# Fetching token rows by DMA in both expert layers of a two-block model, and skipping unused places

## The chip, the cores and the metric

The kernel runs on one core of one Trainium2 chip. The metric is the device time of one execution, in microseconds (us); lower is better. A difference is told as a difference of medians of such executions.

## The reference

The model is two blocks of two layers each over 512 tokens of 1024 features, batch 1. The second block puts 16 meta tokens ahead (528 tokens), and each of its layers ends with a mixture of 32 experts, of which each token uses two. Only this part matters here:

```python
def hier_moe(h, w_grp, b_grp, w_rt, b_rt, w_up, w_down):
    ...
    expert = (g_idx * EXPERTS_PER_GROUP + e_idx).reshape(-1)      # two experts of one group per token
    order = jnp.argsort(expert)
    ...
    x_pad = jnp.zeros((rows, dm), h.dtype).at[dest].set(xt[tok])  # tokens sorted by expert
    ...
    def expert_block(args):
        xb, e = args
        a, u = jnp.split(xb @ w_up[e], 2, axis=-1)                # 1024 -> 2 x 512
        return (jax.nn.silu(a) * u) @ w_down[e]                   # 512 -> 1024
    ...
    y = y_pad.reshape(rows, dm)[dest] * w_sorted[:, None].astype(h.dtype)
    return jnp.zeros_like(xt).at[tok].add(y).reshape(bsz, length, dm)
```

Everything is in 32-bit floats. One expert's weights are 4 MiB (up) and 2 MiB (down). The first expert layer works on all 528 tokens (T = 5 tiles: 16 meta tokens and four tiles of 128), the second only on the 512 that are returned (T = 4 tiles).

## The kernel before

The kernel is one program for five engines, ordered by hand with semaphores. The two expert layers are written by the same functions (`stage_route` and `stage_experts`, driven by `ExpertLayer`), with `layer` 0 or 1. By the profile the first lies from about 1170 to 1680 us, the second from about 2056 us to the end.

**Routing.** `stage_route` normalizes the rows into `keep` (ScalarE, L3909, one signal `scaled` per tile), computes the router's logits, ranks and slots (VectorE), and fills tables: how many rows each expert has, and `used_rows`, which places of an expert's 64-row block are used. An unused place holds the number `SKIPPED` = 8192. `overflow` (L4048 to L4086) is the last part on VectorE; its result is the list of experts with more than 64 rows.

**The expert loop.** Experts run in 16 pairs, 64 places each, 128 places for a pair. TensorE does, for each expert, `tensor_up` (L4180, in two halves, since the weights come in two transfers), a transposition of the gated hidden rows (`tensor_hidden`, L4185) and `tensor_down` (L4192). Between these it prepares the token rows of the next pair in one of two ways:
- `pick` (L4158): a matmul of each of the 8 column blocks of `keep` with a 0/1 matrix over T tiles, 8 x T matmul calls for a pair (each call stands as two instructions in the trace).
- fetching, in `fetching_pair`, only where `fetches` is true, for pairs 1, 4, 7, 10, 13: `number_rows` (L4164) multiplies the 0/1 matrix with a column of row numbers, VectorE moves the 128 numbers to SBUF (L4548), GpSimd issues one indirect DMA (L4480) that brings the rows from the DRAM copy `x_rows` into `fetched_rows`, and TensorE turns them with 8 transpositions (`turn_rows`, L4169).

For fetching, SyncE writes the rows to `x_rows` at the layer's start (L3831, one transfer per tile, after `scaled`), behind the first weight loads (`first_rest`). GpSimd waits for all of these writes ahead of its first store.

**Weights.** SyncE issues the weight loads in a fixed order, up halves of expert e, then down of expert e - 1. An up half is issued when TensorE has used the same half of expert e - 3 (L3683), a down when expert e - 2 is done (L3686): three up buffers, two down buffers. All transfers, those of GpSimd too, run on the core's 16 DMA engines.

**Results.** VectorE copies each expert's result out of PSUM, and GpSimd stores its rows by an indirect DMA (`store`, L4228), whose bound on the row number leaves out the unused places. At the end the rows are gathered back (L4490).

## Time and profile before

| | us |
|---|---|
| median of 3 runs | 2556.58 |
| lowest and highest of them | 2555.43, 2558.81 |
| profiled execution | 2562.04 |
| its span, first to last instruction | 2560.0 |
| TensorE busy | 2438.2 (95%) |
| VectorE, ScalarE, GpSimd busy | 1081.8, 631.6, 641.6 |

The page of the profile lists busy time by engine, the span in 40 slices (64 us each) with the DMA rate in each, and the chain of work that ended last. A busy TensorE is not one at its peak, since matmuls are pipelined, and the share of 95% says little by itself: the DMA rate per slice has to be read beside it. "PEclk" is the granted TensorE clock, 1.00 for the full one.

### The profile page before, as it was taken

Reading aid. Unit: us, or ns where it says so; the run is one execution under the profiler, and the core shown is the slowest. Engines: PE = TensorE matmul, PEld = TensorE weight load, DVE = VectorE, ACT = ScalarE, POOL = GpSimd, SP = SyncE. Lnnn points to the kernel's source line nnn. Section 1 sums busy time; section 2 is a strip of 40 time slices with the busy share of each in tenths; the row PEclk is TensorE's granted clock in tenths of the full one; section 3 lists DMA queues with packets and bytes.
Section 4 is the critical chain, followed back from the end, with each engine's and each line's share of the span. In section 5 each row is a group of like instructions: output and inputs, shape, how many; then the busy total and the mean of one; then the engine's idle time right before and its main releaser. Section 6 shows DMA issues by size and latency. Waiting matters only on the chain. (4 is left out here: it accounts for less than half of the span.)

```text
span 2560.0 us, 38209 instructions
## 1 busy us (share of the span) xinstructions
PE 2438.2 (95%) x15334; PEld 1350.1 (53%) x15334; DVE 1081.8 (42%) x2131; ACT 631.6 (25%) x1461; POOL 641.6 (25%) x753
## 2 busy tenths in 40 slices
PE   8998989999999999999999999989999999999998
PEld 5554446856644444546445445458556454545543
DVE  4636544574254554755221122164667551111113
ACT  2217113342312222812010000032455120100100
POOL 1734344462134231430100000120355200000001
PEclk9999999999999999999999999999999999999999
DMA  5521022110211312155999999951111469999998
GB/s 194 192 96 59 34 95 67 57 34 3 91 37 58 101 66 71 47 217 230 394 425 425 426 426 426 411 199 66 35 35 35 167 269 424 425 426 426 427 425 355
DMA packets 119467, 537.28 MB, mean 210 GB/s; under 512 B 24734, under 2 KB 41118, under 8 KB 86560
## 3 DMA queue, kind: packets, MB, share of 16 engines
q1 hardware_dynamic: 111440, 516.23, 50.4%
q0 software_dynamic: 7888, 19.14, 2.0%
q8 instruction: 94, 1.54, 0.2%
q14 instruction: 45, 0.37, 0.0%
HBM read 509.89 MB, written 33.06 MB: 212 GB/s over the span
## 5 line engine op out<-in xcount | busy, mean ns | idle before, releaser
L4180 PE MATMUL psum<-arena,hidden_T 128*64 128x512 f32 x1376 | 303.0, 592 | 0.0
L4192 PE MATMUL psum<-weight_ring,hidden_T 128*64 128x512 f32 x1024 | 239.6, 611 | 18.4 <-DMA weight_ring<-in_moe_w_down 17.5
L4158 PEld LDWEIGHTS psum<-hidden_T,arena 128*128 128x128 f32 x1832 | 212.4, 192 | 40.6 <-issue 40.6
L4158 PE MATMUL psum<-hidden_T,arena 128*128 128x128 f32 x1832 | 226.3, 278 | 0.0
L4180 PEld LDWEIGHTS psum<-arena,hidden_T 128*64 128x64 f32 x1376 | 100.6, 137 | 193.2 <-issue 193.1
L4438 ACT ACTIVATE hidden_T<-psum 128x256 f32<-128x256 f32 x64 | 24.6, 384 | 702.3 <-PE psum L4180 702.3
L4180 PE MATMUL psum<-weight_ring,hidden_T 128*64 128x512 f32 x672 | 149.2, 594 | 0.0
L4192 PEld LDWEIGHTS psum<-weight_ring,hidden_T 128*64 128x64 f32 x1024 | 71.1, 140 | 143.6 <-issue 134.4
L4174 DVE TENSOR_TENSOR hidden_T<-psum,norm_gains 128x512 f32<-128x512 f32 x64 | 43.8, 691 | 242.3 <-PE psum L4180 153.0
L4228 POOL DMA_INDIRECT expert_rows_out<-hidden_T,small x30 | 29.8, 992 | 457.1 <-DVE hidden_T L4540 403.5
L4228 POOL DMA_INDIRECT expert_rows_out<-arena,small x30 | 29.8, 994 | 386.8 <-DVE arena L4540 345.5
L4937 PE MATMUL psum<-weight_ring,hidden_T 128*128 128x512 f32 (+1 forms) x320 | 125.3, 520 | 0.3 <-DVE arena L5293 0.3
L407 POOL TENSOR_TENSOR arena<-arena,constants 128x1 f32<-128x1 f32 (+6 forms) x90 | 100.7, 1119 | 7.5
L403 POOL TENSOR_SCALAR arena<-arena 128x1 f32<-128x1 f32 (+6 forms) x90 | 31.4, 349 | 263.0 <-DVE arena L3330 78.4
L4180 PEld LDWEIGHTS psum<-weight_ring,hidden_T 128*64 128x64 f32 x672 | 47.7, 137 | 90.3 <-issue 90.1
L5131 POOL TENSOR_TENSOR weight_ring<-arena 128x256 f32<-128x256 f32 x56 | 41.7, 745 | 182.0 <-PE psum L4985 103.8
L4526 DVE TENSOR_TENSOR hidden_T<-hidden_T,psum 128x256 f32<-128x256 f32 x50 | 20.8, 415 | 151.8 <-ACT hidden_T L4438 151.7
L4540 DVE COPY hidden_T<-psum 128x512 f32<-128x512 f32 x25 | 17.3, 692 | 146.3 <-PE psum L4192 146.3
L4937 PEld LDWEIGHTS psum<-weight_ring,hidden_T 128*128 128x128 f32 x320 | 55.9, 192 | 32.5 <-issue 28.9
L620 DVE TENSOR_TENSOR hidden<-hidden,psum 128x512 f32<-128x512 f32 x48 | 32.1, 683 | 95.1 <-PE psum L515 95.1
L515 PE MATMUL psum<-arena 128*128 128x512 f32 x160 | 70.5, 594 | 1.8 <-DVE hidden L620 1.8
L3110 PE MATMUL psum<-weight_ring,arena 128*128 128x512 f32 x144 | 66.2, 606 | 0.6 <-DVE arena L3323 0.6
(675 smaller groups left out, 4429.3 us busy)
## 6 DMA issues: line engine op xcount, KB each, us to landing
arena<-in_moe_w_up SPq DMA_DIRECT2D x86, 2048.0 KB, 22.9
weight_ring<-in_moe_w_down SPq DMA_DIRECT2D x64, 2048.0 KB, 21.3
weight_ring<-in_moe_w_up SPq DMA_DIRECT2D x42, 2048.0 KB, 21.9
weight_ring<-in_hg_w_in SPq DMA_DIRECT2D x8, 2048.0 KB, 10.3
weight_ring<-in_ev_w_in SPq DMA_DIRECT2D x8, 1536.0 KB, 9.4
weight_ring<-in_fox_w_in SPq DMA_DIRECT2D x6, 2048.0 KB, 8.9
weight_ring<-in_od_w_in SPq DMA_DIRECT2D x5, 2048.0 KB, 8.0
weight_ring<-in_ple_w_gate SPq DMA_DIRECT2D x4, 2048.0 KB, 9.9
```

The lines of the kernel that those rows point to most:

```text
L403: g.nc.gpsimd.tensor_scalar(out, sums, scale, EPS, ALU.mult, ALU.add).then_inc(*chain.up())
L407: g.nc.gpsimd.tensor_tensor(out, out, power, ALU.pow).then_inc(*done.up())
L515: last = nc.tensor.matmul(where[n](p), a[:, k, :], b[:, k, :], start=k == 0 and n in (1, 5, 6), stop=k == 3, skip_group_check=n in (2, 3, ...
L620: nc.vector.tensor_tensor(dst, dst, where[n](p), ALU.add).then_inc(*added.up())
L3110: last = nc.tensor.matmul(where[n](p), left[:, k, :], moving, start=k == 0 and n in (1, 5, 6), stop=k == 3, skip_group_check=n in (2, 3, 4 ...
L4158: last = nc.tensor.matmul(g.psum[:, c // 4, (c % 4) * P:(c % 4 + 1) * P], keep[:, i, c * P:(c + 1) * P], row[:, i, :], start=i == 0, stop= ...
L4174: return nc.vector.tensor_tensor(xT[:, a, :, :], g.psum[:, a, :].rearrange("p (k r) -> p k r", k=4), gain[:, 4 * a:4 * a + 4].unsqueeze(2) ...
L4180: last = nc.tensor.matmul(g.psum[64 * q:64 * q + 64, 2 + n, :].rearrange("p (s c) -> p s c", s=2), xT[:, k // 4, k % 4, ROWS * n:ROWS * n ...
L4192: last = nc.tensor.matmul(g.psum[64 * q:64 * q + 64, 6 + n, :], aT[:, k % 2, 64 * (k // 2):64 * (k // 2) + 64], down[b][:, k, 512 * q:512 ...
L4228: return nc.gpsimd.indirect_dma_start(out=halves, out_offset=bass.IndirectOffsetOnAxis(ap=used_rows[:, e:e + 1], axis=0), in_=y[e % 2], in ...
L4937: last = mm(bank(u % 2)[:, 0:cols], g.hT[:, k, a:a + n], w[:, k, at % 512:at % 512 + cols], **flags)
L5131: op(dv[:, :, 0, :], mid, bv[:, :, 0, :], ALU.subtract).then_inc(*subbed.up())
```

## The change

`fetches` becomes true for both layers, so the second layer too writes its rows to DRAM (4 transfers of 512 KB), and its pairs 1, 4, 7, 10 and 13 run `fetching_pair`. Row numbers are offset by -8192 in the constant table, and VectorE adds 8192 as it moves them, so that a place that no row matches gets 8192 and not 0; the indirect DMA gets a bound of T x 128 - 1 on the row number and leaves out numbers above it. Since such places are no longer written, `fetched_rows` is zeroed once per layer by a memset on VectorE at the end of `overflow`. The semaphore of the fetches gets a base, since it is now used twice.

```diff
-    c["row_numbers"] = i[:, None] + P * np.arange(len(TILES))[None, :]
+    c["row_numbers"] = i[:, None] + P * np.arange(len(TILES))[None, :] - SKIPPED
...
-        self.fetches = not layer
+        self.fetches = True
...
         v.tensor_copy(over, ovf).then_inc(*chain.up())
+        if fetches:
+            dve.wait_ge(*chain.last())
+            v.memset(fetched_rows, 0.0).then_inc(*chain.up())
         dve.wait_ge(*chain.last())
...
-    fetched = g.sem("expert_rows_fetched") if fetches else None
+    fetched = g.sig("expert_rows_fetched") if fetches else None
...
-                pe.wait_ge(fetched, 16 * i + 16)
+                pe.wait_ge(fetched.sem, 16 * i + (fetched.base + 16))
...
-                                                 in_offset=bass.IndirectOffsetOnAxis(ap=xg_rows, axis=0)).then_inc(fetched, 16)
+                                                 in_offset=bass.IndirectOffsetOnAxis(ap=xg_rows, axis=0),
+                                                 bounds_check=T * P - 1, oob_is_err=False).then_inc(fetched.sem, 16)
...
-                nc.vector.tensor_copy(xg_rows, g.psum[:, 5, 0:1]).then_inc(numbers_placed.sem, 1)
+                nc.vector.tensor_scalar(xg_rows, g.psum[:, 5, 0:1], float(SKIPPED), None, ALU.add).then_inc(numbers_placed.sem, 1)
...
     if fetches:
         numbered.count = numbers_placed.count = 5
+        fetched.count = 80
```

## Rows read from the trace of the kernel before

**Rows 1.** The page, slices: the DMA rate in 40 equal slices of the span.
```profile
GB/s 194 192 96 59 34 95 67 57 34 3 91 37 58 101 66 71 47 217 230 394 425 425 426 426 426 411 199 66 35 35 35 167 269 424 425 426 426 427 425 355
```

**Rows 2.** Busy time by stretch: both expert loops, then the second layer's start.
```profile
core 0: us, PE busy (x) PEld busy (x) DVE busy (x) ACT busy (x) POOL busy (x), PEclk, DMA share, GB/s
1254.00:1614.00 360.00, 345.52 (x1914) 167.69 (x1912) 72.83 (x127) 33.83 (x60) 29.09 (x29) 0.98 1.01 425
2104.00:2519.00 415.00, 410.71 (x2342) 208.58 (x2340) 77.10 (x140) 40.24 (x72) 27.26 (x28) 1.00 1.01 426
...
2078.00:2088.00 10.00, 10.00 (x77) 7.59 (x77) 8.02 (x25) 0.00 (x0) 0.00 (x0) 1.00 0.02 7
```

**Rows 3.** The chain that ended last, second layer: start us, us, what.
```profile
2113.56 6.87 PE psum L4180 x32
...
2128.00 6.87 PE psum L4180 x32
...
2427.92 3.67 PE psum L4192 x16
...
2458.32 3.67 PE psum L4192 x16
...
2488.77 3.67 PE psum L4192 x16
...
2518.93 3.65 PE psum L4192 x16
```

**Rows 4.** Timeline of PE, first layer: fetching pair 7, the waits of 10, 13.
```profile
1403.78 7.04 PE L4180 MATMUL psum<-arena,hidden_T 128*64 128x512 f32 x32
...
1423.74 1.09 PE L4169 MATMUL psum<-constants,arena 128*128 128x128 f32 x8 [0.38 <-DMA arena<-expert_rows_in,small]
1430.49 5.40 PE L4192 MATMUL psum<-weight_ring,hidden_T 128*64 128x512 f32 x16 [5.65 <-DMA weight_ring<-in_moe_w_down]
1435.70 7.05 PE L4180 MATMUL psum<-arena,hidden_T 128*64 128x512 f32 x32
...
1521.96 5.74 PE L4192 MATMUL psum<-weight_ring,hidden_T 128*64 128x512 f32 x16 [3.78 <-DMA weight_ring<-in_moe_w_down]
...
1613.73 5.93 PE L4192 MATMUL psum<-weight_ring,hidden_T 128*64 128x512 f32 x16 [3.78 <-DMA weight_ring<-in_moe_w_down]
```

**Rows 5.** Busy time by stretch, just after the wait in pair 7.
```profile
1432.00:1434.00 2.00, 2.00 (x8) 0.60 (x6) 0.00 (x0) 0.00 (x0) 0.00 (x0) 0.50 0.98 418
```

**Rows 6.** DMA queues, 1241 to 1253 us (first fetch): packets, MB, share.
```profile
q0 software_dynamic: 151, 0.52, 10.7%
```

**Rows 7.** DMA queues, 1213 to 1660 us, then 2100 to 2530 us.
```profile
q0 software_dynamic: 3120, 6.70, 3.9%
...
q0 software_dynamic: 2377, 3.92, 2.4%
```

**Rows 8.** Timeline of SP's weight loads: first layer's pair 1, second layer's start.
```profile
1251.87 0.38 SPq L3686 DMA_DIRECT2D weight_ring<-in_moe_w_down  x1
...
2088.34 3.73 SPq L3683 DMA_DIRECT2D arena<-in_moe_w_up  x2
```

**Rows 9.** DMA issues at 2120 us and 1251.87 us: KB, us to landing.
```profile
weight_ring<-in_moe_w_up SPq DMA_DIRECT2D x1, 2048.0 KB, 13.0
...
weight_ring<-in_moe_w_down SPq DMA_DIRECT2D x1, 2048.0 KB, 7.7
```

**Rows 10.** Timelines of DVE, ACT and PE at the second layer's start.
```profile
2056.92 0.48 DVE L3954 MEMSET arena<- 32x512 f32 x1 [0.16 <-issue]
...
2091.75 0.18 DVE L4086 CAST arena<-arena 128x17 int32<-128x17 f32 x1
2092.09 0.42 DVE L4526 TENSOR_TENSOR hidden_T<-hidden_T,psum 128x256 f32<-128x256 f32 x1 [0.16 <-ACT hidden_T L4438]
...
2067.62 2.14 ACT L3909 ACTIVATE arena<-hidden,arena 128x1024 f32<-128x1024 f32 x1
...
2093.37 0.38 PE L4185 MATMUL psum<-constants,hidden_T 128*128 128x128 f32 x2
```

## The prediction, made before the result was known

> **What bounds the kernel now.** I read the DMA rate per slice first. It is 425 to 427 GB/s in two stretches and below 270 elsewhere [rows 1]: these two are the expert loops. Stretch by stretch the 16 DMA engines are busy all the time there, share 1.01, in the first layer and in the second [rows 2]. A TensorE that is 96 to 99% busy beside a full DMA needs a second look: which of the two would wait if the other were faster?
>
> The chain of waits answers for the second layer. Early on, TensorE takes 2128.00 - 2113.56 = 14.44 us for an expert, one after the other without a wait [rows 3]. Late in the loop the chain goes through loads of down weights, and the second experts of successive pairs start their down matmul 30.4, 30.45 and 30.16 us apart [rows 3]: 15.2 us an expert, where TensorE needs 14.44. So the weights come slower than TensorE works; it lives on the buffers filled ahead, and then waits. **The second loop is bound by the DMA stream, not by TensorE**, from its first load on; TensorE's near full busy share hides this.
>
> In the first layer TensorE waits for a down load at the end of fetching pairs 7, 10 and 13, by 5.65, 3.78 and 3.78 us [rows 4]. After the last of these it waits for no weights again, so what starts at 1613.73 us carries the rest of that layer with it.
>
> What counts is therefore bytes in the stream and gaps in it, up to the last load that TensorE waits for: at 1613.7 us in the first layer, at 2518.8 us in the second. TensorE's own savings count only after those points.
>
> **What the change removes and adds: the TensorE side.** A fetching pair takes 1430.49 - 5.65 - 1403.78 = 21.06 us to the start of its second down matmul, plus 3.6 for that: 24.7, with a 0.38 us wait for rows inside [rows 4]. A plain pair of the second layer takes 28.9 (2 x 14.44). So 4.2 us are taken from TensorE five times, 21 us in all. Nearly all of it turns into longer waits for down weights, as in the first layer. I count 0.
>
> **The fetches in the second layer.** One full fetch is 128 rows, 0.52 MB, and takes 10.7% of 12 us on all 16 engines: 1.28 us, or 10.0 ns a row [rows 6]. How many places are used can be read from the stores, which already skip. In the first layer the software queue moves 6.70 MB in the loop; less 5 fetches of 0.524 MB, that is 4.08 MB over 30 stores, 33 rows of 4 KB an expert; in the second, 3.92 MB over 30 stores, 32 rows [rows 7]. A pair thus uses 64 of its 128 places in the second layer, and 66 in the first. Five fetches of 64 rows add 5 x 0.64 = **+3.2 us** of stream, all ahead of the last wait. Bounds: if a skipped place costs as much as a fetched one, 5 x 1.28 = 6.4. From below: three pairs with one fetch take 1521.96 - 1430.49 = 91.5 and 91.8 us in the first layer, three without take 91.0 in the second [rows 3, 4], so a full fetch may cost only 0.6, and half of it 0.3: 1.5 for five. I take 3.2, as it is the engines' own time.
>
> **The skipped places in the first layer.** 62 unused places at 10 ns save 0.62 us a fetch. The first fetch saves nothing: after it the stream runs dry anyway (next part). The other four lie ahead of 1613.7 us: **-2.5 us**; 0 if skipping is not cheaper, -3.1 if all five count.
>
> **A gap in the stream at the second layer's first fetching pair.** In a fetching pair TensorE does both ups before the first down, so SP, whose loads stand in a fixed order, holds the next down load, and the up loads behind it, until then. In the first layer it is issued 19.4 us after pair 1 starts (at 1251.87), and lands 7.7 us later [rows 8, 9]. Pair 1 of the second layer starts at 2113.4, its numbering is 0.2 us shorter with four tiles, so the load goes out at 2132.6 and lands at 2140.3. The load ahead of it, issued at 2120.6, lands at 2133.6 [rows 9], with the fetch beside it at 2134.3, and 2 MiB at 426 GB/s are 4.9 us: without a gap it would land at 2139.2. Gap **+1.1 us**, bounds 0 and 2. Later fetching pairs find a queue that is full: the first layer's whole loop past 1254 us shows share 1.01 with four fetching pairs in it [rows 2]. The loads now come earlier than TensorE's pace asked for, which gives back about 0.4 us of small holes up to 2140 us: **-0.4**.
>
> **The clock after the wait.** After each long wait in the first layer the down matmuls take 5.40, 5.74 and 5.93 us [rows 4] where 3.67 is usual [rows 3], at a granted clock of 0.50, the 1.2 GHz level [rows 5]; before the wait it was full. In the second layer each cycle of three pairs asks 91.0 + 0.6 us of the stream and 2 x 28.9 + 24.7 = 82.5 of TensorE, so waits of 6 to 8 us will appear at pairs 7, 10 and 13, where the clock of before was full, 1.00 over the whole loop [rows 2]. Only the last matters. After pair 13's second down weights have landed, TensorE now needs about 5.6 us until the next pair and 25.3 to its second down (28.9 - 3.6): 31.0 with the 0.14 us between landing and start; before it was 30.3. **+0.7 us**, bounds 0 (no half clock) and 1.1. The Trainium skill ("TensorE: Matmul & The Clock Gate", Part 1) says it the other way round: the array's default is the throttled clock, and activity lifts it. By that rule it is the change's gain on TensorE that buys slow matmuls; the trace agrees, with 0.50 after a wait of 5.65 us. A longer stay at 0.50 is a rival below.
>
> **What is hidden.** The 4 writes to `x_rows` are 2.1 MB, 4.9 us. Their last input is ready at 2069.8 [rows 10], the loads queued ahead end at 2078, and then the DMA is idle until the next load at 2088.34 [rows 2, 8]: they end near 2083, 5 us to spare. On SP they stand behind `first_rest` and ahead of a load that waits until 2088 anyway; GpSimd's first store, which waits for them, follows the first expert's down matmul, which ends near 2099 (14.44 us ahead of 2113.56). Uncovered, they would cost up to 4.9. The memset of 1024 columns is put at 1.0 us, twice the 0.48 of one with 512 [rows 10]. It runs from about 2092.0 on VectorE, and the gating queued behind it moves from 2092.09 to 2093.0; it ends at 2093.4, TensorE wants it at 2093.37 [rows 10]: **+0.1**, once in each layer counted as nothing more, at most 1.0 each. Adding 8192 while the numbers are moved, and the issue on GpSimd, of whose time the loop takes 27 of 415 us [rows 2], cost nothing. A fetch that lands late makes TensorE wait about 0.4 us [rows 4], inside the longer wait that follows.
>
> **Sum.** Second layer +3.2 + 1.1 - 0.4 + 0.7 = +4.6; first layer -2.5; memsets +0.1: **+2.2 us**. Against the profiled execution, 2562.0 + 2.2 = 2564.2; this execution stands 5.4 us above the median of the three, so on the median I predict 2558.8. With the bounds of the fetch price: cheap fetches (0.6) give 1.5 + 1.1 - 0.4 + 0.7 - 1.2 + 0.1 = +1.8; skipping that saves nothing gives 6.4 + 1.4 + 0.1 = +7.9.
>
> **Rivals.** (a) *Skipping doesn't cheapen a fetch*: if places left out keep their turn on the engines, the time is +7.9: 2564.5, slower. For it: the queue counts 2377 packets for 30 stores, 79 each, where 32 rows are used of 64 places [rows 7], so a place left out seems to keep a packet. Against it: the stores' share follows their bytes (2.4% of 430 us is 10.3 us for 3.92 MB, 2.6 us per MB, and 2.5 for a full fetch) [rows 6, 7]. Chance 0.10. (b) *TensorE's 21 us come through*, if the stream is not the bound: 2556.6 - 21 = 2536, faster. It needs weights that wait for TensorE at 2519 us, where TensorE waits for them [rows 3]. 0.05. (c) *The writes to `x_rows` collide with the weights*: +4.9 on top, 2563.7, slower. It decides if they end after 2088. 0.06. (d) *The half clock lasts*, after pair 13, through the next up matmuls too: they take 6.9 us [rows 3], at half clock another 6.9 past the last wait, 2565.7, slower. It decides if the longer waits of the second layer let the clock come back later; in the first layer's rows the up matmuls after the slow down are back at 7.05 us [rows 4]. 0.04. The rule of the Trainium skill named above bears on this rival, and no run here shows it. (e) *The first layer gains more than the second loses*, if the gap and the slow matmul stay out and all five first-layer fetches count: 3.2 - 0.4 - 3.1 = -0.3, 2556.3, within my range. 0.16. The forecast itself: 0.59.
>
> **How the numbers follow.** A difference of 0.2%, 5.1 us, is about what a measurement of this kernel can tell from no change. The forecast and (e) lie within it; (a), (c) and (d) above it, (b) below it. Within: 0.75. Slower: 0.20. Faster: 0.05. The three runs of before spread by 3.4 us, so the range goes from 2553.0 to 2565.0, which leaves out (b), (d) and the ends of the others.
>
> **What would show it.** In the second loop: DMA share still 1.01, about 1.3 MB more in the software queue; first-layer loop, about 1.3 MB less. Waits of 6 to 8 us ahead of L4192 in the second layer's late fetching pairs, with clock 0.50. The last waited down load lands about 4 us later after the layer's start; the first layer's last wait ends about 2.5 us earlier. The forecast is wrong if the fetches' queue takes as much time for half the bytes, if the DMA share falls below 1 in either loop, or if the up load at 2088 is pushed back.

## The result, and the profile after

| | before | after |
|---|---|---|
| median, us | 2556.54 (6 runs) | 2565.75 (6 runs) |
| lowest and highest | 2554.45, 2558.81 | 2561.91, 2568.77 |
| profiled execution, its span | 2562.04, 2560.0 | 2566.78, 2564.9 |

The ratio of the times is 1.0039, 95% interval 1.0026 to 1.0051: the change costs some 9 us (6.6 to 13). The forecast was 2558.8, within the 5.1 us that it took for no difference; 2565.75 lies 0.75 us above the end of its range. The prediction was wrong.

Times at the same place of two executions are shifted against each other, so all stretches below start at a layer's first up matmul. A "second down matmul" of a pair is the down matmul of its second expert. "The stretch" of a layer is the time from there to the start of the second down matmul of pair 13, the last one that waits long. These are the first up matmuls on TensorE's timeline, before and then after, first layer and second layer (start us, us, engine, line, what).

```profile
1201.76 7.09 PE L4180 MATMUL psum<-weight_ring,hidden_T 128*64 128x512 f32 x32
2084.46 7.09 PE L4180 MATMUL psum<-arena,hidden_T 128*64 128x512 f32 x32
```
```profile
1202.71 7.09 PE L4183 MATMUL psum<-weight_ring,hidden_T 128*64 128x512 f32 x32
2081.43 7.09 PE L4183 MATMUL psum<-arena,hidden_T 128*64 128x512 f32 x32
```

TensorE's timeline of after: the second down matmuls that wait, of pairs 7, 10 and 13 in the first layer, of pairs 4, 7, 10 and 13 in the second, then that of pair 14, and the tail.

```profile
1431.14 5.48 PE L4195 MATMUL psum<-weight_ring,hidden_T 128*64 128x512 f32 x16 [4.66 <-DMA weight_ring<-in_moe_w_down]
1521.92 6.17 PE L4195 MATMUL psum<-weight_ring,hidden_T 128*64 128x512 f32 x16 [3.65 <-DMA weight_ring<-in_moe_w_down]
1613.51 6.45 PE L4195 MATMUL psum<-weight_ring,hidden_T 128*64 128x512 f32 x16 [3.32 <-DMA weight_ring<-in_moe_w_down]
...
2215.39 5.35 PE L4195 MATMUL psum<-weight_ring,hidden_T 128*64 128x512 f32 x16 [2.83 <-DMA weight_ring<-in_moe_w_down]
2306.83 6.24 PE L4195 MATMUL psum<-weight_ring,hidden_T 128*64 128x512 f32 x16 [5.78 <-DMA weight_ring<-in_moe_w_down]
2399.68 5.90 PE L4195 MATMUL psum<-weight_ring,hidden_T 128*64 128x512 f32 x16 [7.08 <-DMA weight_ring<-in_moe_w_down]
2491.87 5.88 PE L4195 MATMUL psum<-weight_ring,hidden_T 128*64 128x512 f32 x16 [7.10 <-DMA weight_ring<-in_moe_w_down]
...
2522.97 3.65 PE L4195 MATMUL psum<-weight_ring,hidden_T 128*64 128x512 f32 x16
...
2546.03 3.65 PE L4195 MATMUL psum<-weight_ring,hidden_T 128*64 128x512 f32 x16 [0.47 <-ACT hidden_T L4445]
2550.49 7.14 PE L4215 MATMUL psum<-arena 64*128 64x512 f32 x32 [0.81 <-ACT arena L4461]
```

The second layer of before, pairs 13 and 14, and its tail:

```profile
2488.77 3.65 PE L4192 MATMUL psum<-weight_ring,hidden_T 128*64 128x512 f32 x16 [0.66 <-DMA weight_ring<-in_moe_w_down]
2518.93 3.65 PE L4192 MATMUL psum<-weight_ring,hidden_T 128*64 128x512 f32 x16 [0.68 <-DMA weight_ring<-in_moe_w_down]
2545.58 7.14 PE L4212 MATMUL psum<-arena 64*128 64x512 f32 x32
```

What the reader is to see: in the second layer TensorE finishes early at every fetching pair, and from pair 4 on it then stands still for weights, up to 7.10 us where it waited under 1 us before. Its saved work has turned into waiting. Against [rows 3, 4]:

- First layer, stretch: 1613.73 - 1201.76 = 411.97 before, 1613.51 - 1202.71 = 410.80 after: **-1.17 us**. The slow down matmul behind it takes 6.45 us instead of 5.93.
- Second layer, stretch: 2488.77 - 2084.46 = 404.31 before, 2491.87 - 2081.43 = 410.44 after: **+6.13 us**.
- From there to pair 14's second down matmul: 30.16 before, 31.10 after, **+0.9**.
- In the tail TensorE is idle 0.81 us ahead of L4215, where before it went on at once: **+0.8**.

To the end of TensorE's work that is -0.65 us in the first layer (there the slow matmul gives some of the gain back) and +7.95 in the second, 7.3 together. Two single executions are compared here; the medians' difference of 9.2 has 7.3 within its interval, and what lies between is not assigned. The two also differ where the change gives TensorE nothing else to do: after reaches its first expert layer 0.95 us later, and takes 3.3 us less from pair 14's second down matmul there to the second layer's first up matmul, so that the spans differ by 4.9 us only (the profiled execution of before is 5.5 us above its median, that of after 1.0).

Where the 6.1 us come from is seen in the stream. Busy time by stretch of after: both loops; ten microseconds at the first fetching pair; and right behind a long wait (engines, then granted clock, DMA share, GB/s).

```profile
core 0: us, PE busy (x) PEld busy (x) DVE busy (x) ACT busy (x) POOL busy (x), PEclk, DMA share, GB/s
1254.00:1614.00 360.00, 346.99 (x1921) 168.67 (x1921) 73.41 (x127) 34.71 (x61) 30.95 (x29) 0.98 1.01 425
2104.00:2519.00 415.00, 387.58 (x2053) 179.49 (x2051) 75.88 (x142) 39.09 (x69) 34.50 (x33) 0.96 1.00 423
...
2126.00:2136.00 10.00, 9.96 (x52) 3.82 (x50) 3.69 (x6) 2.05 (x3) 1.02 (x1) 1.00 0.79 302
...
2492.00:2494.50 2.50, 2.50 (x8) 0.73 (x10) 0.00 (x0) 0.00 (x0) 0.00 (x0) 0.50 0.97 413
```

TensorE is busy for 387.58 us of the second loop, 23 less than before [rows 2], and the loop is longer all the same. The DMA rate over it is 423 GB/s, not 426: 415 x 3 / 426 = 2.9 us of stream are missing, and nearly all of that is missing in ten microseconds. The DMA view of 2114 to 2138 us (40 slices of 0.6 us) and SyncE's loads there show how:

```profile
GB/s 410 382 410 382 416 444 444 505 437 437 437 410 437 437 437 355 410 471 485 362 375 492 451 355 300 28 27 0 191 177 314 423 423 396 382 444 430 417 547 437
```
```profile
2129.85 0.39 SPq L3686 DMA_DIRECT2D weight_ring<-in_moe_w_down  x1
2130.51 0.92 SPq L3683 DMA_DIRECT2D arena<-in_moe_w_up  x2
```

The stream runs dry at 2129 us, and SyncE issues the held down load only at 2129.85. Bytes flow at full rate again from about 2132.6. The seven slices from 300 to 314 lack 1945 GB/s x 0.6 us = 1.17 MB, 2.7 us.

The software queue over both loops, first layer (1213 to 1660 us), then second (2100 to 2530 us): packets, MB, share.

```profile
q0 software_dynamic: 3120, 5.46, 3.2%
...
q0 software_dynamic: 3040, 5.22, 3.2%
```

Against [rows 7]: 1.24 MB less in the first layer, 1.30 MB more in the second. The packets of the first layer stay at 3120, so a skipped place keeps its packet and loses its bytes.

### The profile page after: what moved, and what is told of

Its sections match the earlier page's. It is cut to its first block and busy times, and to the rows that moved or that the text cites. A ratio compares the mean times of both kernels' runs of the same rounds, so it can differ in the third digit from the quotient of the medians.

```text
span 2564.9 us, 37727 instructions
## 1 busy us (share of the span) xinstructions
PE 2419.2 (94%) x15094; PEld 1322.9 (52%) x15094; DVE 1084.4 (42%) x2138; ACT 631.6 (25%) x1461; POOL 650.7 (25%) x758
## 5 line engine op out<-in xcount | busy, mean ns | idle before, releaser
L4195 PE MATMUL psum<-weight_ring,hidden_T 128*64 128x512 f32 x1024 | 249.1, 631 | 37.8 <-DMA weight_ring<-in_moe_w_down 36.8
L4441 ACT ACTIVATE hidden_T<-psum 128x256 f32<-128x256 f32 x64 | 24.6, 384 | 686.5 <-PE psum L4183 686.5
L4161 PEld LDWEIGHTS psum<-hidden_T,arena 128*128 128x128 f32 x1512 | 175.1, 192 | 32.5 <-issue 32.5
L4161 PE MATMUL psum<-hidden_T,arena 128*128 128x128 f32 x1512 | 186.3, 278 | 0.0
L4183 PE MATMUL psum<-weight_ring,hidden_T 128*64 128x512 f32 x672 | 149.3, 594 | 0.0
L4445 ACT ACTIVATE hidden_T<-psum 128x256 f32<-128x256 f32 x64 | 24.6, 384 | 176.0 <-PE psum L4188 176.0
```

Source lines behind the costliest of these rows:

```text
L4161: last = nc.tensor.matmul(g.psum[:, c // 4, (c % 4) * P:(c % 4 + 1) * P], keep[:, i, c * P:(c + 1) * P], row[:, i, :], start=i == 0, stop= ...
L4183: last = nc.tensor.matmul(g.psum[64 * q:64 * q + 64, 2 + n, :].rearrange("p (s c) -> p s c", s=2), xT[:, k // 4, k % 4, ROWS * n:ROWS * n ...
L4195: last = nc.tensor.matmul(g.psum[64 * q:64 * q + 64, 6 + n, :], aT[:, k % 2, 64 * (k // 2):64 * (k // 2) + 64], down[b][:, k, 512 * q:512 ...
```

## The experiments

Stretches are worked out as above from each kernel's own profile, one execution each; the whole time is a median. "Ratio" is to executions of the kernel before that were measured beside it (their median in brackets); it is an estimate from all executions and not the quotient of the two medians. What each kernel is stands under the headings below.

| kernel | first layer | second layer | whole time, us | ratio, interval |
|---|---|---|---|---|
| before | 411.97 | 404.31 | 2556.54 | |
| changed | 410.80 | 410.44 | 2565.75 | 1.0039, 1.0026 to 1.0051 |
| skipping in first layer only | 411.07 | 403.27 | 2557.77 (2556.42) | 1.0007, 0.9997 to 1.0017 |
| both layers, no skipping | 412.27 | 411.51 | 2565.50 (2556.42) | 1.0031, 1.0017 to 1.0044 |
| second layer without rows | | 407.28 | 2563.07 (2556.42) | 1.0023, 1.0013 to 1.0034 |
| other order of loads | 409.02 | 408.08 | 2560.68 (2556.42) | 1.0015, 1.0005 to 1.0025 |
| half down loads, plain | | 400.82 | 2551.77 (2554.28) | 0.9986, 0.9970 to 1.0002 |
| half down loads, fetching | | 374.99 | 2530.03 (2554.28) | 0.9900, 0.9881 to 0.9918 |
| held | 411.47 | 410.53 | 2561.88 (2554.28) | 1.0027, 1.0017 to 1.0037 |
| second layer from pair 4 | 410.87 | 407.74 | 2563.42 (2554.28) | 1.0036, 1.0024 to 1.0048 |
| padded | 411.02 | 410.41 | 2564.94 (2554.75) | 1.0029, 1.0016 to 1.0042 |
| order and held | 409.09 | 408.39 | 2557.51 (2554.75) | 1.0002, 0.9991 to 1.0014 |
| first layer: order, held | 408.93 | 403.94 | 2553.07 (2554.75) | 0.9994, 0.9982 to 1.0005 |
| first layer: pairs 7, 10, 13 | 410.95 | 403.30 | 2556.66 (2554.75) | 1.0005, 0.9995 to 1.0015 |
| no rows, other order | 409.27 | 403.87 | 2555.67 (2557.02) | 1.0000, 0.9988 to 1.0011 |
| first layer: order, held, padded | 409.88 | 403.85 | 2555.54 (2557.02) | 0.9996, 0.9984 to 1.0007 |
| first layer: pairs 1, 4, 7 | 409.67 | 404.06 | 2553.03 (2557.02) | 0.9992, 0.9980 to 1.0004 |

Six of these kernels run the second layer as before, and their stretches there go from 403.27 to 404.31, 403.8 in the mean; with the other order the first layer's go from 408.93 to 409.88 in five. A difference of a stretch of less than 1 us is therefore not told by two single profiles, and 6.13 us against the one profile of before is 6.7 against the mean of the six.

### Is the second loop bound by the stream? Half of each down load

The rival is that TensorE or its hand-overs set the pace. Half of each down load of the second layer is left out, in the kernel before and in the changed one.

```diff
-        return sp.dma_start(self.down[n].rearrange("p (k j) f -> p k (j f)", j=2), self.wd[bass.ds(e, 1)].rearrange("a (k p j) f -> p (a k) (j f)", p=P, j=2))
+        kept = slice(0, 1 if self.layer else 2)
+        return sp.dma_start(self.down[n].rearrange("p (k j) f -> p k (j f)", j=2)[:, kept], self.wd[bass.ds(e, 1)].rearrange("a (k p j) f -> p (a k) (j f)", p=P, j=2)[:, kept])
```

> The kernel before, but each down load of the second layer brings only one half of its weights (the other half is left out, so the second layer's sums are not the reference's). The stream then carries 5 MiB an expert, 12.3 us at 426 GB/s, less than the 14.44 us that TensorE takes. If the second loop of before is bound by the stream, the waits for down weights go, three pairs take 6 x 14.44 = 86.6 us instead of 91.0, and from the layer's first up matmul to the second down matmul of pair 13 it takes about 404.3 - 10 = 394 or less. If TensorE or the hand-over between engines bounds it, three pairs still take 91 us.

> The changed kernel with the same half of each down load left out in the second layer, to be held against the plain one beside it. If the fetches gain nothing because the stream is the bound, then here, where it is not, TensorE's 4.2 us a fetching pair come through: up to pair 13's second down matmul five such pairs are 15 to 21 us shorter than in the plain one, and the whole time falls by that much. If the fetching pairs lose in their own hand-overs (waits for numbers, rows, memsets, bound check), the difference stays near the +6 us of the full kernels, or anywhere well under 15.

TensorE's timeline around pairs 13 and 14, plain and then fetching:

```profile
2482.94 3.65 PE L4193 MATMUL psum<-weight_ring,hidden_T 128*64 128x512 f32 x16
2497.38 3.65 PE L4193 MATMUL psum<-weight_ring,hidden_T 128*64 128x512 f32 x16
2511.81 3.65 PE L4193 MATMUL psum<-weight_ring,hidden_T 128*64 128x512 f32 x16
```
```profile
2455.85 3.60 PE L4196 MATMUL psum<-weight_ring,hidden_T 128*64 128x512 f32 x16
2460.63 3.65 PE L4196 MATMUL psum<-weight_ring,hidden_T 128*64 128x512 f32 x16
2475.06 3.65 PE L4196 MATMUL psum<-weight_ring,hidden_T 128*64 128x512 f32 x16
2489.50 3.65 PE L4196 MATMUL psum<-weight_ring,hidden_T 128*64 128x512 f32 x16
```

Without the full load no down matmul waits for weights, and experts follow each other every 14.43 us. The same change that costs 6.1 us in the full kernel now shortens the stretch by 400.82 - 374.99 = 25.8 us, 5.2 a fetching pair (predicted 4.2, counted as nothing), and the whole time by 21.7 (two executions of the fetching kernel). The fetching pair does what it is for; the stream takes it away. The plain kernel's stretch fell by 3.5 us, not by 10: before, the loop is bound by TensorE as long as the buffers last and by the stream only later, so I had put the stream's share of that loop too high. TensorE alone needs 400.82 us there and waits for the stream only from 2427.92 us on, in the profile of before.

### What the fetches' bytes, empty places and the gap cost

Skipping in the first layer alone (the second layer as before):

```diff
-        self.fetches = True
+        self.fetches = not layer
```

> The change without its second layer: only the first layer fetches, and skips unused places. Theory (the stream sets the time, by the bytes it carries and the gaps in it): the first layer, from its first up matmul to the second down matmul of pair 13, takes 412.0 us before and 410.8 in the changed kernel; it stays at 410.8 here, the second layer stays at the 404.2 us of before (first up matmul to the landing of pair 13's second down weights), and the whole time is 0.5 to 2.5 us under that of before. Rival (a skipped place costs as much as a fetched one): both layers as before, and the whole time too, within 0.5 us. Rival (the skipping itself slows the kernel, by the longer issue on GpSimd and the memset): slower than before by 1 us or more.

The stretches came as expected, within 1 us: first layer -0.9 against before, second layer -1.0, though its program is that of before. The whole time, expected 0.5 to 2.5 us below before, did not get shorter; it is the same within the interval. So skipping in the first layer brings about 1 us at most, and the loss lies in the second layer's fetches.

Both layers fetching, without the bound (all places fetched, unused ones from row 0):

```diff
-    c["row_numbers"] = i[:, None] + P * np.arange(len(TILES))[None, :] - SKIPPED
+    c["row_numbers"] = i[:, None] + P * np.arange(len(TILES))[None, :]
...
-                                                 in_offset=bass.IndirectOffsetOnAxis(ap=xg_rows, axis=0),
-                                                 bounds_check=T * P - 1, oob_is_err=False).then_inc(fetched.sem, 16)
+                                                 in_offset=bass.IndirectOffsetOnAxis(ap=xg_rows, axis=0)).then_inc(fetched.sem, 16)
...
-                nc.vector.tensor_scalar(xg_rows, g.psum[:, 5, 0:1], float(SKIPPED), None, ALU.add).then_inc(numbers_placed.sem, 1)
+                nc.vector.tensor_copy(xg_rows, g.psum[:, 5, 0:1]).then_inc(numbers_placed.sem, 1)
```

> Both layers fetch, and neither skips: unused places fetch row 0, as the first layer did before. Theory (bytes): second layer's stretch 410.3 us of the changed kernel plus 5 x 64 rows x 10.0 ns = 3.2, so 413.5; first layer back to 412.0 or a little less; the whole time 4.4 to 6 us above the changed kernel. Rival (a skipped place costs as much as a fetched one): both stretches as in the changed kernel, and the same whole time within 1 us.

The second layer is 1.07 us longer than with skipping, not 3: five times 64 unused places, 3.3 ns each. In the first layer the bound saves 412.27 - 410.80 = 1.47 us, four times 0.37. The whole time, expected 4.4 to 6 us longer, is the same with skipping and without (2565.75 and 2565.50), so the gain from skipping shows in the stretches alone. **An unused place, which reads row 0 again and again, was never worth the 10 ns that I took off for it.**

The bound set so that only row 0 would come in the second layer (the token rows of five pairs are left out there):

```diff
-                                                 bounds_check=T * P - 1, oob_is_err=False).then_inc(fetched.sem, 16)
+                                                 bounds_check=T * P - 1 if T > 4 else 0, oob_is_err=False).then_inc(fetched.sem, 16)
```

> The changed kernel with the second layer's fetches kept in every step, but with a bound of 0 on the row number, so that they move next to nothing (the second layer then computes those pairs from zeros and old rows). Theory (bytes): the 1.40 MB of the five fetches are gone, 3.3 us at 426 GB/s; but the gap at pair 1 grows by what the first fetch filled, 0.65, so the stretch to pair 13's second down weights falls from 410.3 to about 407.6, still 3.4 above before for the gap alone. Rival (places, not bytes): 410.3 as before. Rival (no gap, all of the 6.1 us is the fetches): 404.2.

3.16 us less: the rows are paid as bytes, as predicted. But 2.97 us above before remain with nothing moved.

At the first fetching pair SyncE issues the up load of expert 6 ahead of the held down load of expert 4 (the first pass of the loop is written out for it):

```diff
-            with sp.Fori(0, 4) as i:
+            for j in range(6):
+                load_up(3 + j, j % 3)
+                if not (fetches and j == 2):
+                    if fetches and j == 3:
+                        load_down(4, 0)
+                    load_down(2 + j, j % 2)
+            with sp.Fori(1, 4) as i:
```

> The changed kernel with one pair of loads in the other order, in both layers, at the first fetching pair alone: SP issues the up load of expert 6 ahead of the down load of expert 4, so that it does not stand behind a load that waits for pair 1's first down matmul. Theory (gap): the DMA rate no longer falls to 119 to 172 GB/s between 2128 and 2132 us; the second layer's stretch falls from 410.3 us by 2 to 2.8, the first layer's from 410.8 by 1 to 2, and the whole time by 3 to 4.8. Rival (the gap is refilled later, the stream is not the bound there): both stretches within 0.5 us of the changed kernel.

Busy time by stretch of this kernel, the ten microseconds that showed 302 GB/s:

```profile
2126.00:2136.00 10.00, 9.77 (x50) 3.70 (x48) 3.27 (x5) 1.67 (x2) 2.00 (x2) 1.00 1.01 426
```

The gap is gone, and 2.36 us with it; in the first layer, which always had this gap, 1.8. The whole time falls by 5.1 us. Then both of the last two edits at once, other order and no rows:

> The changed kernel with both: the second layer's fetches bounded so that only row 0 would come (the rows are left out of what it computes), and the order of loads at the first fetching pair mended. It tells the price of a fetch in which nothing is moved from that of the gap. Without rows the second layer's stretch to pair 13's second down matmul was 407.3 us, before 404.3; the order took 2.4 us off with rows. If the two add up, 404.9 us: the 3.0 us that were left without rows are 2.4 of gap and 0.6 of five empty fetches. If empty fetches cost what was predicted for used rows' share, nothing but bytes, 404.3. If the gap's price hung on the fetch's bytes, 406 or more.

403.87: less than before by 0.44, level with the 403.8 that the layer takes as before in the mean, and a microsecond less than the sum of the two. That closes the account to about 1 us. With the gap mended the rows cost 408.08 - 403.87 = 4.21 us, 0.84 a fetch; with the gap there, 3.16, since the first fetch's rows travel while the stream stands still anyway. Without rows to fill it the gap costs 407.28 - 403.87 = 3.4 us. Five empty fetches and the earlier loads together cost nothing that can be told.

The second layer fetching from pair 4 on only (pair 1 matches on TensorE):

```diff
+LATE = (0, 1)
...
+    late = LATE[layer]
...
-            with pe.Fori(0, 5) as i:
+            for low, high in ((0, late), (late, 5)):
...
+                with pe.Fori(low, high) as i:
+                    here = fetches and low >= late
...
+                        if here and j == 2:
                             fetching_pair(i)
...
-                if fetches and e % 6 == 2:
+                if fetches and e % 6 == 2 and e // 6 >= late:
...
```

> The changed kernel, but the second layer fetches in pairs 4, 7, 10 and 13 only; pair 1 matches on TensorE as before. This takes away the gap in the stream at the first fetching pair (2.85 us by the slices' rates) and one fetch of 64 rows (0.65 to 1.1). From the layer's first up matmul to pair 13's second down matmul: 410.4 - 3.5 to 4 = 406.5 to 407. If the gap costs nothing at the end, it is 409.4 to 409.8. The whole time 3 to 5 us below the changed kernel.

407.74, 2.7 us less, between the two expectations: if the first fetch's rows are nearly free, as the account above has it, what goes is the gap alone. The whole time missed what was expected, 3 to 5 us less: held against the kernel before beside each, this kernel is 9.1 us longer and the changed one 9.2. A longer idle time in the tail (1.99 us where the changed kernel has 0.81) gave 1.2 us back; the rest is not assigned.

### The slow matmul behind the wait

TensorE runs unread matmuls ahead of the late waits (`hold`; 3 in the first layer, 6 in the second, from pair 7 on).

```diff
+                hold(g, g.psum[:, 5, :], held)
                 pe.wait_ge(h_placed.sem, 2 * p + (h_placed.base + 2))
                 pe.wait_ge(dn_in[1].sem, 16 * turn_down + (dn_in[1].base + 16))
...
-            with pe.Fori(0, 5) as i:
...
+            for low, high, held in ((0, 2, 0), (2, 5, 6 if layer else 3)):
+                with pe.Fori(low, high) as i:
...
```

> The changed kernel; in fetching pairs 7, 10 and 13 TensorE runs matmuls that nobody reads (3 of 512 columns in the first layer, 6 in the second, some 0.9 us each) ahead of the wait for the second down weights, so that it doesn't stand still for long there. They fit into the waits of 3.3 and 5.8 to 7.1 us. If the slow down matmul (5.5 to 6.5 us) comes from standing still, it takes about 3.7 in those pairs and the part behind each layer's last wait gets 2.2 to 2.8 us shorter, less what TensorE had to spare there: about 1 us in the second layer, 0.5 to 2.5 in the first, 1.5 to 3.5 in the whole time. If the slow matmul comes from weights that are still arriving, it stays.

TensorE's timeline of this kernel, pairs 10 and 13 of the second layer (each unread matmul stands as two instructions):

```profile
2389.14 5.32 PE L429 MATMUL psum<-constants 128*128 128x512 f32 x12
2396.24 3.65 PE L4195 MATMUL psum<-weight_ring,hidden_T 128*64 128x512 f32 x16 [1.79 <-DMA weight_ring<-in_moe_w_down]
...
2481.12 5.32 PE L429 MATMUL psum<-constants 128*128 128x512 f32 x12
2488.45 5.35 PE L4195 MATMUL psum<-weight_ring,hidden_T 128*64 128x512 f32 x16 [2.02 <-DMA weight_ring<-in_moe_w_down]
```

In pair 10 the down matmul takes 3.65 us instead of 5.90, with weights that land as late as before; so it is the standing still, at a granted clock of 0.50 (the 1.2 GHz level) behind it, and not the weights. In pair 13 it took 5.35 us behind what was left of the wait, and only 0.4 us came back up to pair 14's second down matmul; in the first layer, where the last one took 3.65, 1.9 us. Of the six pairs with unread matmuls four came to 3.65 us; the first layer's pair 10 still took 5.18, behind a wait of 2.83. The whole time is 3.9 below the changed kernel's by the medians, 1.6 when each is held against the kernel before beside it. The Trainium skill ("TensorE: Matmul & The Clock Gate", Part 1) has activity release the throttle; the 3.65 behind the unread matmuls agrees.

Order and unread matmuls together, both layers fetching (the two edits as above):

> The changed kernel, both layers fetching, with two of its losses mended at once: the up load of expert 6 goes out ahead of the down load of expert 4 at the first fetching pair, and TensorE runs unread matmuls in the late waits. Second layer to pair 13's second down matmul 408.1 us as with the order alone, first layer 409.0, down matmuls after the waits mostly 3.65. What is left against the kernel before is the bytes of five fetches (+3.8 us) in the second layer against -2.9 and -2 in the first: whole time 2555 to 2559, no difference to the kernel before that can be told. If order and held don't add up, 2560 to 2562.

1.0002: **the change with these two repairs costs nothing that can be told, and gains nothing**. The second layer is still 4.1 us longer, the bytes of five fetches; the first layer pays for it with 2.9 us in its stretch and 3.5 up to pair 14's second down matmul.

### The idle time in the tail

Eight matmuls more at the end of the overflow loop's body, which never runs here, in both layers:

```diff
                 pe.wait_ge(tv, by_vector * j + by_vector)
+                hold(g, g.psum[:, 5, :], 8)
```

> The changed kernel with 8 more matmuls at the end of the overflow loop's body in both layers. That body runs no time on this data, so no work is added; only TensorE's code behind it lies further on. In the changed kernel TensorE stands idle 0.81 us ahead of the last to_tokens matmuls of the second layer, in the kernel before not at all. If this idle time comes from where the code lies, it changes by more than 0.3 us in one of the two layers (values from 0 to 2.4 were seen in other kernels). If it comes from the fetches, it stays near 0.8 in the second layer and 0 in the first. All else as in the changed kernel: 410.4 us to pair 13's second down matmul, whole time the same within 2 us.

TensorE's timeline of this kernel, the tail:

```profile
2546.60 3.65 PE L4195 MATMUL psum<-weight_ring,hidden_T 128*64 128x512 f32 x16 [0.47 <-ACT hidden_T L4446]
2550.19 7.14 PE L4215 MATMUL psum<-arena 64*128 64x512 f32 x32
```

The 0.81 us are gone in a program whose only difference is code that does not run. So the tail's +0.8 goes with the program's code, as far as one execution of each can tell, and not with the fetches. The trace of after put it down to ScalarE's L4461, but here the same matmuls start at 2550.19 us, ahead of that instruction's counterpart at 2550.30, so they do not need it. The same place was idle 2.44 us without skipping, 1.82 with the other order, 0 with the unread matmuls, and there 1.86 us showed in the first layer's tail. Transfers of instructions lie near these idle times in the DMA view, in kernels with and without one; that the fetch of code is what TensorE waits for is argued, not shown.

### Looking for a version that beats both

The first layer with skipping, order and unread matmuls, the second as before (the edits as above, and this one):

```diff
-        self.fetches = True
+        self.fetches = not layer
```

> The first layer fetches and skips, with the order and the unread matmuls; the second layer matches on TensorE as before. First layer to pair 13's second down matmul 409.0 us (before 412.0) and the slow down matmul of 5.9 gone; second layer as before, 404.3. The sum is -2.9 - 2 = about -5 us on the kernel before by the trace's stretches, 2551 to 2554. If what the skip-first-only kernel lost outside these stretches is lost here too (it stood 2 to 3 us above what its stretches say), 2553 to 2556.

The same with the never-run matmuls at the end of the overflow body:

```diff
                 pe.wait_ge(tv, by_vector * j + by_vector)
+                hold(g, g.psum[:, 5, :], 8)
```

> The first layer fetching with the mended order and the unread matmuls, the second layer as before, and the 8 never-run matmuls at the end of the overflow body in both layers. Without them TensorE stood idle 1.69 us ahead of to_tokens in the first layer's tail. If that is a matter of where the code lies, the idle time changes here, and if it goes away the whole time falls by 1.7 us, to about 2551.4 or 0.2% below the kernel before. If it belongs to the fetching program, it stays at 1.7 and the time near 2553.

The first layer fetching in pairs 7, 10 and 13 only, without the other order:

```diff
-        self.fetches = True
+        self.fetches = not layer
...
+LATE = (2, 0)
...
+            for low, high in ((0, late), (late, 5)):
...
+                    here = fetches and low >= late
...
```

> The second layer as before; the first layer fetches in pairs 7, 10 and 13 alone, with the bound. TensorE then needs 27 x 15.33 + 11.7 - 3 x 6.0 = 407.6 us to pair 13's second down matmul, and the stream, without the gap of the first fetching pair and two fetches, about 407: the two come out level, 407.5 to 409 with short waits and no slow down matmul after the last. Against before: -3 to -4.5 there and -2 behind it, whole time 2550 to 2554. If the stream were not what sets the first layer, fewer fetches would cost TensorE 6 us each and the time would be 5 us or more above before.

And in pairs 1, 4 and 7 only, with the other order:

```diff
-        self.fetches = True
+        self.fetches = not layer
...
+            for low, high in ((0, 3), (3, 5)):
+                with pe.Fori(low, high) as i:
+                    here = fetches and low == 0
...
+                if fetches and e % 6 == 2 and e // 6 < 3:
...
```

> The second layer as before; the first layer fetches in pairs 1, 4 and 7 alone, with the bound and the mended order, without unread matmuls. With fetches only in pairs 7, 10 and 13 the stretch stayed at 411.0: the DMA rate fell to 391 to 420 GB/s between 1300 and 1450 us, as TensorE, at 15.33 us an expert, was late to free the buffers. Here TensorE runs ahead early, so the stream should stay at 425, and two late fetches are saved: 408.9 - 2 x 0.9 = 407, TensorE's own bound 407.6, so 407.5 to 408.5, with no wait over 1 us and no slow down matmul behind it, and a whole time of 2551 to 2554. If the price of a fetch is its bytes alone wherever it stands, late fetches would have gained as well, which they didn't; if the stream falls behind here too, 411.

Fetching late missed: the stretch stays at 410.95, with a wait of 3.77 us. Fetching early, TensorE waits for no down load of pairs 10 and 13; from pair 7 on the stretch goes at its own pace, 91.99 us for three pairs, though 409.67 is 1.2 above the range that was expected. Busy time by stretch, 1300 to 1450 us, late and then early; last, of the late one, the part ahead of pair 7 and ten microseconds at it:

```profile
1300.00:1450.00 150.00, 149.49 (x855) 75.18 (x855) 29.60 (x51) 14.08 (x25) 11.37 (x11) 1.00 1.00 414
```
```profile
1300.00:1450.00 150.00, 148.11 (x828) 71.92 (x825) 30.85 (x54) 14.67 (x27) 13.96 (x13) 1.00 1.01 425
```
```profile
1300.00:1420.00 120.00, 120.00 (x697) 61.96 (x697) 22.43 (x39) 10.88 (x19) 7.78 (x8) 1.00 1.01 420
1426.00:1436.00 10.00, 9.49 (x50) 3.64 (x48) 3.13 (x6) 2.05 (x3) 1.02 (x1) 1.00 0.84 318
```

Late, the stream loses 150 x 12 / 426 = 4.2 us there, for two reasons. While TensorE does plain pairs, at 15.33 us an expert, it frees buffers more slowly than the stream could fill them: 120 x 6 / 426 = 1.7 us ahead of pair 7. And the gap, which the expectation had as gone, is back at pair 7, now the first fetching pair: SyncE issues the held down load at 1430.58 us, and 10 x 108 / 426 = 2.5 us are missing. The early version keeps the stream full, but it has the other order of loads too, so the 1.3 us between the two stretches are not the place of the fetches alone. In the padded version the idle time in the first layer's tail went from 1.69 to 0.90 us, not away, and the whole time did not fall. The three versions with early fetches stand 1.5 to 4.0 us below the kernel before by their medians, and each interval takes in 1: none of them beats it by an amount that can be told.

## Why the prediction was wrong

The mechanism held where it was needed: TensorE's time turns into waits of 5.8 to 7.1 us, and the fetches are paid in bytes of the stream. Half loads show it by -25.8 us. That the stream bounds the loop "from its first load on" was too strong, as TensorE alone takes 400.82 of the 404.31 us. What failed are the sizes of two terms, the gap and the first layer's skipping, and two terms that the sum did not have; all of these to the same side.

| term | predicted | measured | from |
|---|---|---|---|
| rows of five fetches | +3.2 | +3.2 beside the gap, 4.2 without it | without rows; no rows and order |
| gap at the first fetching pair | +1.1 (0 to 2) | +3.4, 2.4 to 2.7 net of what travels in it | no rows with either order; order; from pair 4 |
| earlier loads, with five empty fetches | -0.4 | -0.44; +0.1 against the mean of six | no rows and order |
| memsets | +0.1 | 0.3 at pair 1's first up matmul, within the row above | trace |
| slow clock behind the last wait | +0.7 | +0.9 | trace, 31.10 - 30.16 |
| tail | 0 | +0.8 | trace; padded |
| first layer, skipping | -2.5 (-3.1 to 0) | -1.2 to -1.5; -0.65 at its end | trace; no skipping |

**The gap** is the largest miss, and it was outside its bounds. The forecast had the held load at 19.2 us from pair 1's start, carried over to after at 2129.6, and it came at 2129.85; the load ahead lands 13.2 us after its issue where 13.0 was taken. What failed is the step from landings to stream: I set one landing against another and read 1.1 us. Nearly all bytes of the load ahead had come by 2129 us, two before its landing was told, and the next bytes in number came about a microsecond after the issue; in the seven slices between, 2.7 us of stream are missing. The count should have been made in GB/s by slice.

**Skipping in the first layer** was sized from the price of a used row, 10 ns a place. The trace of before had offered a smaller number (three pairs with a full fetch only 0.6 us longer than three without), and I had kept it as a bound and not as the value. For used rows the 10 ns were about right: 0.63 to 0.84 us for 64 rows is 10 to 13 ns. For unused places it was 3 to 6.

**The slow matmul in the first layer** had no term. It grew from 5.93 to 6.45 us and took back 0.5 of the 1.2 us.

**The tail** had no term either, and could not have been read from the trace of before.

Of the rivals, (d) named the time nearest to the result, 2565.7, and (a) the next, 2564.5; both by mechanisms that the runs speak against, so their nearness is luck. So is the -0.4 of the earlier loads, a size that single profiles cannot tell from 0. Against (a), five fetches that move no row cost nothing that can be told beside the gap. What is true of it is that skipping saves little, since the places it skips were cheap when they were fetched. (b) falls with the whole time, and its condition is what the half loads made true: there 21.7 us came through. (c) falls: the next weight load behind the writes to `x_rows` went out at 2085.30 us, 3.87 us after the first up matmul, where before it was 2088.34 - 2084.46 = 3.88. (d) falls: the up matmuls behind pair 13's slow down matmul are back at full pace, 7.05 us, and pair 14's second down matmul comes 31.10 us after pair 13's, 0.1 from the forecast's 31.0.

```profile
2497.57 7.05 PE L4183 MATMUL psum<-arena,hidden_T 128*64 128x512 f32 x32
```

(e) falls: the gap and the slow matmul, which it wanted out, both came.

The terms that failed upward (gap +2.3, the first layer to its end +1.85, tail +0.8, slow clock +0.2) take the sum from +2.2 to the +7.3 of the traces. What lies between that and the medians' 9.2 stays open. Some 0.5 us of it may be that the profile of before has the longest second layer of the six. With skipping in the first layer only, too, the whole time (+1.4 by the medians) stands above what the stretches say (-1.9), and no run here shows where.

## What to carry to other kernels

Before work is moved from an engine to DMA, ask which of the two would be waited for last, and price it in bytes of the stream; leaving out half of a load is a quick way to see which one bounds, as it turned +6 us into -26. A gap is to be counted in GB/s by slice and not from landing to landing, and a queue with a fixed order should let the next transfer go first where the one ahead must wait. In the first layer plain pairs held the stream at 420 GB/s, and early fetches kept it at 425; that saved compute pays most in a loop's first rounds is argued from this, not shown.

## What the runs showed of the hardware

- By the stretches, a fetch whose unused places all name row 0 costs 0.2 to 0.4 us more than one that skips them (62 to 64 places of 4 KB; sums of 1.07 us over five fetches and 1.47 over four), while 64 different rows cost 0.63 to 0.84. The bytes are counted all the same (6.46 MB in the second layer's loop without skipping, 5.22 with); why the repeated row is so cheap was not tried.
- A skipped place keeps its packet: 3120 packets in the first layer's loop with skipping and without, 6.70 MB and 5.46 MB.
- TensorE's idle time between loops went with code that never runs: 0.81 us to 0 with eight matmuls more in a loop body that is passed over, and values from 0 to 2.4 us over the kernels here, one execution each.
